# Reordering the prologue of a two-layer modulated backbone: the scale's pieces first, the shift's columns as separate short products

### Which function is being tuned?

```python
def _trunk_layer(x, mod, lp, ctx):
    sh1, sc1, g1, sh2, sc2, g2 = jnp.split(mod, N_MOD, axis=-1)
    h = _rms_norm(x, lp['norm1_g']) * (1 + sc1) + sh1
    proj = h @ lp['w_in']
    ...
    x = x + g1 * mix
    h2 = _rms_norm(x, lp['norm2_g']) * (1 + sc2) + sh2
    x = x + g2 * (jnp.square(jax.nn.relu(h2 @ lp['w_ff1'])) @ lp['w_ff2'])
```

### What does the change do?

Transfers: the scale's pieces 4 to 7 come first, the constants K, the tokens X and the first weight chunk are moved up among them, and the shift's pieces 0 to 3 follow. TensorE multiplies four pieces before the first tile and four between the first and second tile. The first two tiles run on 320 columns in both halves; behind the second, `shift_columns` makes their products with the shift, 24 matmuls of two columns for each tile. ACT's and DVE's shift steps move behind the norm, and DVE's split of the first weight chunk moves from the seventh piece to the third. Before, a buffer of its own served each piece; now too, with buffers 0 to 7.

```diff
-            return nc.vector.tensor_tensor(MOD[:, lo:hi, :], bank(7)[:, 0:2 * (hi - lo)]...
+            c = 2 * lo if hi <= 2 * KT else 0
+            return nc.vector.tensor_tensor(MOD[:, lo:hi, :], bank(7)[:, c:c + 2 * (hi - lo)]...
...
-        pro_buf = [4, 5, 6, 7, 8, 0, 1, 2]
+        pro_buf = [4, 5, 6, 7, 0, 1, 2, 3]
+        pro_seq = [4, 5, 6, 7, 0, 1, 2, 3]
...
+                    if j == 1:
+                        sp.dma_start(K[:, :], t["K"]).then_inc(k_in, 16)
                     if j == 2:
-                        sp.dma_start(K[:, :], t["K"]).then_inc(k_in, 16)
-                    if j == 3:
                         sp.dma_start(X[:, :, :, :], t["xT"]).then_inc(x_in, 16)
+                        sp.dma_start(RAW[0][:, :], t["ws"][0]).then_inc(raw_in[0], 16)
                     if j == 6:
-                        sp.dma_start(RAW[0][:, :], t["ws"][0]).then_inc(raw_in[0], 16)
-                    sp.dma_start(ADA[pro_buf[j]][:, :, :], t["ada"][0, j]).then_inc(pro_in[j], 16)
-                sp.dma_start(RAW[1][:, :], t["ws"][1]).then_inc(raw_in[1], 16)
+                        sp.dma_start(RAW[1][:, :], t["ws"][1]).then_inc(raw_in[1], 16)
+                    sp.dma_start(ADA[pro_buf[j]][:, :, :], t["ada"][0, pro_seq[j]]).then_inc(pro_in[j], 16)
...
-                shift_hi(0)
                 for k in range(KT):
                     norm_hi(0, k)
...
+                        if j == 0 and l == 0:
+                            act.wait_ge(pro_mod, 3)
+                            shift_hi(0)
...
-                for j in range(8):
+                def pro_row(j):
...
-                    if j == 6:
+                for j in range(4):
+                    if j == 2:
                         split_lo(0)
-                dve.wait_ge(pro_tr, 8)
+                    pro_row(j)
+                dve.wait_ge(pro_tr, 4)
                 dve.wait_ge(setup, 32)
-                ada_bias(0, 2 * KT, VA[:, 0:2 * KT]).then_inc(pro_mod, 1)
+                ada_bias(KT, 2 * KT, VA[:, KT:2 * KT]).then_inc(pro_mod, 1)
                 dve.wait_ge(pro_mod, 1)
                 ada_gain(0, KT, VA[:, 2 * KT:3 * KT]).then_inc(pro_mod, 1)
-                shift_lo(0)
                 dve.wait_ge(pro_mod, 2)
                 for k in range(KT):
                     norm_lo(0, k)
+                for j in range(4, 8):
+                    pro_row(j)
+                dve.wait_ge(pro_tr, 8)
+                ada_bias(0, KT, VA[:, 0:KT]).then_inc(pro_mod, 1)
+                dve.wait_ge(pro_mod, 3)
+                shift_lo(0)
...
+                def shift_columns(j):
+                    for k in range(KT):
+                        cols = slice(k * CH + j * P, k * CH + (j + 1) * P)
+                        for n, (w, m) in enumerate(((HI[0], HH), (HI[0], HL), (LO[0], HH))):
+                            last = pe.matmul(bank(2 * j)[:, HT:W1], w[:, cols], m[:, k, 0, HT:W1],
+                                             start=(k + n == 0), stop=(k == KT - 1 and n == 2))
+                    last.then_inc(S["w_mm"], 1)
+                pro_half(0)
+                for j in range(1, 4):
+                    pro_half(j)
+                    pro_turn(j - 1)
+                pro_turn(3)
...
-                    pe.wait_ge(S["h_sl"], 2 * l + 1)
+                    if l:
+                        pe.wait_ge(S["h_sl"], 2 * l + 1)
                     for j in range(PT_):
-                        wstat(t0 + j, g0 + j // 2, HH, HL, W1, S["h_lo"], 16 * l, 2 * l if j == 1 else None)
+                        early = l == 0 and j < 2
+                        wstat(t0 + j, g0 + j // 2, HH, HL, HT if early else W1, S["h_lo"], 16 * l, 2 * l if j == 1 else None,
+                              signal=not early)
+                        if early and j == 0:
+                            pro_half(4)
+                            for n in range(5, 8):
+                                pro_half(n)
+                                pro_turn(n - 1)
+                            pro_turn(7)
+                        if early and j == 1:
+                            pe.wait_ge(S["h_sl"], 1)
+                            shift_columns(0)
+                            shift_columns(1)
```

More of the change, by code:

```diff
@@ L338, in ada_bias @@
         def ada_bias(lo, hi, vec):
-            return nc.vector.tensor_tensor(MOD[:, lo:hi, :], bank(7)[:, 0:2 * (hi - lo)].rearrange("p (j g) -> p j g", g=2),
+            c = 2 * lo if hi <= 2 * KT else 0
+            return nc.vector.tensor_tensor(MOD[:, lo:hi, :], bank(7)[:, c:c + 2 * (hi - lo)].rearrange("p (j g) -> p j g", g=2),
                                            vec.unsqueeze(2).broadcast_to([P, hi - lo, 2]), ALU.add)
@@ L391, in _ @@
                         refill(0)
-                        sp.wait_ge(pro_mm, 8)
                     else:
@@ L399, in _ @@
                     sp.dma_start(ROW[:, :], t["row"][l].partition_broadcast(P)).then_inc(S["par_in"], 16)
+                    if l == 0:
+                        sp.wait_ge(pro_mm, 8)
                     ada_load(0)
@@ L1407, in _, with wstat @@
             def _(pe):
-                def wstat(tile, g, mh, ml, n, lo, c, norm=None, tail=None, half=None):
+                def wstat(tile, g, mh, ml, n, lo, c, norm=None, tail=None, half=None, signal=True):
                     s, u = g % 2, tile % 2
@@ L1429, in wstat @@
                                                  start=(k == 0 and f), stop=(k == KT - 1 and e_))
-                    last.then_inc(S["w_mm"], 1)
+                    if signal:
+                        last.then_inc(S["w_mm"], 1)
                 def norm_sums(q):
@@ L1444, in norm_turn, with pro_half, pro_turn @@
                     last.then_inc(nrb, 1)
[L1446 to L1453, removed]
+                def pro_half(j):
+                    pe.wait_ge(pro_in[j], 16)
                     if j:
                         pe.wait_ge(pro_ev, j)
-                        ada_turn(pe, MODB[(j - 1) % 2], j - 1).then_inc(pro_tr, 1)
+                    ada_half(pe, pro_buf[j], j).then_inc(pro_mm, 1)
+                def pro_turn(j):
+                    pe.wait_ge(pro_ev, j + 1)
+                    if j == 0:
+                        pe.wait_ge(k_in, 16)
+                    ada_turn(pe, MODB[j % 2], pro_seq[j]).then_inc(pro_tr, 1)
+                def shift_columns(j):
[4 more added lines that the diff above has]
+                                             start=(k + n == 0), stop=(k == KT - 1 and n == 2))
+                    last.then_inc(S["w_mm"], 1)
+                pe.wait_ge(silu_c, 1)
+                pro_half(0)
[3 more added lines that the diff above has]
+                pro_turn(3)
                 used = [0] * 4
```

### Where does the old version spend its time?

One profiled execution on the slowest core, in us unless ns is written; L12 is line 12 of the kernel. 1 busy time (PEld: TensorE's weight loads), 2 busy tenths in 40 slices (PEclk: granted clock), 3 DMA queues, 4 the chain that ended last, 5 costly groups with the idle time before them and its releaser, 6 DMA issues. The chain is left out here.

```text
span 2017.4 us, 33494 instructions
## 1 busy us (share of the span) xinstructions
PE 1895.6 (94%) x14599; PEld 1777.9 (88%) x14599; DVE 932.7 (46%) x1404; ACT 675.0 (33%) x1041; POOL 455.1 (23%) x334
## 2 busy tenths in 40 slices
PE   5999999887999999999999999987789999999996
PEld 3999976676999999999999999667789999999996
DVE  3455665576633223232555466557665232332323
ACT  2454246422332231313335432662223313131221
POOL 4000010253431130402430000104434304031244
PEclk7999999898999999999999999998989999999998
DMA  8445120101142222121254432100021221212111
GB/s 341 147 154 175 64 69 1 38 1 59 63 188 84 105 84 84 63 80 68 84 200 167 134 122 74 27 6 34 2 99 66 81 84 64 84 63 84 66 60 53
DMA packets 45634, 177.65 MB, mean 88 GB/s; under 512 B 21072, under 2 KB 22864, under 8 KB 26032
## 3 DMA queue, kind: packets, MB, share of 16 engines
q1 hardware_dynamic: 43952, 174.02, 24.1%
q10 hardware_dynamic: 1536, 1.48, 0.2%
HBM read 166.72 MB, written 8.68 MB: 87 GB/s over the span
## 5 line engine op out<-in xcount | busy, mean ns | idle before, releaser
L1428 PE MATMUL PS<-HH,HI 128*128 128x322 f32 (+1 forms) x1792 | 421.3, 316 | 5.2 <-DVE HL L945 5.2
L1428 PE MATMUL PS<-HL,HI 128*128 128x322 f32 (+1 forms) x1792 | 415.7, 313 | 0.0
L1428 PE MATMUL PS<-HH,LO 128*128 128x322 f32 (+1 forms) x1792 | 414.6, 313 | 0.0
L613 ACT CAST HI<-RAW 128x2048 fp32r<-128x2048 f32 x96 | 182.8, 1904 | 530.8 <-PE PS L1428 496.1
L1428 PEld LDWEIGHTS PS<-HH,HI 128*128 128x128 f32 x1792 | 304.0, 191 | 9.5 <-issue 9.4
L1428 PEld LDWEIGHTS PS<-HH,LO 128*128 128x128 f32 x1792 | 306.4, 192 | 0.0
L1428 PEld LDWEIGHTS PS<-HL,HI 128*128 128x128 f32 x1792 | 305.8, 192 | 0.0
L1428 PE MATMUL PS<-FH,HI 128*128 128x320 f32 x1280 | 293.1, 310 | 1.4 <-DVE FLO L1324 1.4
L1428 PE MATMUL PS<-FH,LO 128*128 128x320 f32 x1280 | 291.3, 309 | 0.0
L938 DVE TENSOR_TENSOR LO<-RAW,HI 128x2048 fp32r<-128x2048 f32 x96 | 232.5, 2422 | 106.1 <-ACT HI L613 106.1
L1428 PE MATMUL PS<-FL,HI 128*128 128x320 f32 x1152 | 262.4, 309 | 0.0
(11 more groups left out here) (274 smaller groups left out, 2283.0 us busy)
## 6 DMA issues: line engine op xcount, KB each, us to landing
RAW<-ws SPq DMA_DIRECT2D x96, 1024.0 KB, 4.8
ADA<-ada SPq DMA_DIRECT2D x48, 1024.0 KB, 5.0
X<-xT SPq DMA_DIRECT2D x1, 2560.0 KB, 15.9
X<-xT SPq DMA_DIRECT2D x2, 1280.0 KB, 5.7
xs<-X SPq DMA_DIRECT2D x1, 2560.0 KB, 8.4
X<-xs SPq DMA_DIRECT2D x2, 1280.0 KB, 5.5
yT<-YB SPq DMA_DIRECT2D x8, 320.0 KB, 2.2
ROT<-rot SPq DMA_DIRECT2D x2, 1024.0 KB, 4.8
```

What stands on the lines that cost most here:

```text
L613: nc.scalar.copy(HI[g % 2][:, :], RAW[g % 2][:, :]).then_inc(hi_ready, 1)
L1428: last = pe.matmul(bank(2 * u + a)[:, 0:e], w[:, cols], m[:, a, 0:e], start=(k == 0 and f), stop=(k == KT - 1 and e_))
```

### What were the times without the change?

| | before |
|---|---|
| median of 3 runs | 2023.76 us (2022.51 to 2023.80) |
| the profiled execution's own time | 2019.22 us |
| its span | 2017.4 us |
| mean granted TensorE clock | 0.974 |
| busy, share of the span: PE, DVE, ACT, POOL | 94%, 46%, 33%, 23% |
| busy in the first 40 us: PE, DVE, ACT, POOL | 20.75, 6.78, 3.60, 19.12 us |
| granted clock at 10 to 20, 20 to 30, 30 to 40, 40 to 50, 50 to 55 us | 1.00, 0.60, 0.50, 0.54, 1.00 |

### What was expected?

TensorE was taken as the limit, with the third tile's start deciding. Terms -2.2 (earlier first tile), +7.3 (pieces) and +4.3 (short products) gave 9.4 us slower, tempered to 8: 2032 us, range 2021 to 2038.

### What happened to the run time?

Slower: a run takes 0.58% more time than it did.

| | before | after |
|---|---|---|
| median | 2022.51 us of 5 runs | 2034.81 us of 5 runs (2031.29 to 2037.41) |
| ratio after to before | | 1.0058, 95% interval 1.0040 to 1.0076 |
| span of the profiled execution | 2017.4 us | 2031.0 us |

The changed kernel is slower, by 12.3 us in the medians. The first group is from TensorE's timeline of the kernel after, the lines that answer to the earlier trace rows: start, length, engine, line, operation, and in brackets the idle time before.

What follows compares the result with a forecast made beforehand.

Steps and rivals of the forecast that it cites:

- The norm begins about 31 us, some 10 us earlier: Before the first tile: the fourth scale piece lands near 25 us, so the norm begins about 31, some 10 us earlier.
- If VectorE's low parts of the normalised data and GpSimd's sums of squares alternate: First tile: seven low parts each wait some 1.4 us; tile ends near 51.7 instead of 53.9, only 2 us gained.
- The four pieces of the shift between the tiles cost 7.3 us: Between first and second tile: four pieces and turns, four times 1.07 plus 0.61 and a bubble, add 7.3 us.
- The 48 short products cost 4.3 us, at most 5.6: Shift's columns of the first two tiles: ten one-column records took 1.17 us, so at most 5.6; 4.3 taken.
- Sum 9.4 us, tempered to 8: Whole kernel: -2.2 + 7.3 + 4.3 = 9.4 us slower, tempered to 8 because alternation was seen on few operations.
- the doubt about turns: First tile: VectorE and GpSimd alternating was seen on few operations only, so the 9.4 us sum was tempered to 8.
- The strongest counter-case: First tile ends near 41.7 us, 12.2 earlier; short products 2.8 us, pieces 7.3; total 2021.7 us. No separate chance given.

Runs made afterwards that it cites:

- the six kernels: Kernel before (2022.51 us), changed kernel (2034.81), and the changed kernel with GpSimd pause (2029.16), one short product per tile (2026.42), no shift pieces (2022.83), pause plus one product (2019.29).
- both kernels that held GpSimd's sums back: Changed kernel with GpSimd's sums paused after the fifth slice until the low parts are made: alone 2029.16 us; also with one short product per tile, 2019.29 us.

### Why the change made the kernel slower, and which steps of the forecast held

**The main cause.** The changed kernel took 2034.81 us in place of 2022.51 because moving work out of the prologue put more on TensorE's path behind the first tile's start than the earlier start gained. The first tile did start 10.6 us earlier, at 34.24 us in place of 44.88. Against it stand three costs on TensorE's path, all paid before the third tile is done. Counted along the two traces: the first tile takes 14.8 us in place of 9.2 (+5.6), the four pieces of the shift with their turns to features stand between two tiles (+7.2), and the 48 two-column products that make the shift's columns take 5.65 us and leave the clock at half for the matmuls behind them (+0.9 and +1.9). That sums to 10.6 us late behind the third tile (81.83 against 71.31, 10.5). The 7.2 us of the pieces were before in a stretch in which TensorE waited for transfers anyway (4.75 and 1.44 us at two of its pieces), and the shift's columns rode on matmuls of 322 columns, where two columns in 322 are all they add: the second tile took 7.89 us with them and 7.73 without.

**The norm begins about 31 us, some 10 us earlier.** Right: ScalarE's first high part started at 30.82 us in place of 41.23.

**If VectorE's low parts of the normalised data and GpSimd's sums of squares alternate, the low parts end near 48.5 and the first tile, at half clock, near 51.7.** The mechanism is right, and shown: with GpSimd's sums held back until the low parts were made, the 16 low parts took 7.63 us in place of 14.72, from the same start, and the first tile ended at 43.11 in place of 49.05. The size was too large: six GpSimd operations and not seven fell among the low parts, which lost 7.1 us to them, 1.2 and not 1.4 us for each; the low parts ended at 46.66 and the tile at 49.05, so 5.0 us of the gain survived, where 2.2 were forecast. The half clock is right too: until 45.8 us the pairs of products followed each other every 0.53 us, in place of 0.30 at full clock, while the column of the granted clock read 1.00. The Trainium skill says, in "SBUF — State Buffer", section "Who interferes with whom", that a VectorE instruction with two inputs in SBUF contends with a GpSimd instruction that reads SBUF. In its section "Summary: rules for kernel authors" it says that the second one to issue is then blocked until the first finishes. The traces agree: the low parts have two tensors as inputs, and lost 7.1 us to six GpSimd operations of 1.6 us.

**The four pieces of the shift between the tiles cost 7.3 us.** Right: 7.2 in the trace (49.05 to 56.24), and with the pieces loaded but not multiplied the column sums that follow them started 7.2 us sooner (49.02).

**The 48 short products cost 4.3 us, at most 5.6.** This is the step that failed. In themselves they took 5.65 us, 0.118 each on average (0.11 at full clock, 0.21 for the last three, at half clock), which is the bound read from the one-column products (ten in 1.17 us); taking less than the bound had no row behind it. And the sum had no term for the clock: it fell to 0.50 near the end of the short products and cost another 2.8 us. With 46 of the 48 left out the clock stayed at 1.00 through the second and third tile, and the kernel took 2026.42 us, 8.4 less.

**Sum 9.4 us, tempered to 8.** The two misses nearly cancelled: 2.8 too much on the first tile, 1.3 and 2.8 too little on the short products. So it is in part luck that the measured 2034.81 us lies 2.8 us from the forecast 2032. The traces give 10.5 us behind the third tile, so tempering went the wrong way; the doubt about turns, its reason, was unfounded. The offset stays between 10.5 and 10.8 us through the whole first layer. In the second layer, between 1160 and 1480 us, it grows to 13.5; the change touches nothing there, and the profiled execution of before (2019.22 us) was 3.3 us quicker than its median. What differs in that stretch is the granted clock: added up from windows of 2 us, it stood at half for some 24 us before and some 31 after, and 7 us more at half clock can cost up to 3.4. Between 100 and 1160 us the same sum lies anywhere between 31 and 44 us in the profiled executions of the six kernels, though no edit touches that stretch; so the total of one execution can carry some microseconds that the edit did not make.

**The strongest counter-case, VectorE keeping GpSimd out (2021.7 us),** did not occur in this kernel. Forced, by holding GpSimd's sums back until the low parts were made, it gave 2029.16 us: the first tile ended 5.9 us sooner than in the changed kernel, but behind the third tile 3.2 of them were lost again to a clock that fell twice. The short products took 8.1 us there, where the counter-case had 2.8.

**What stays open.** The same four pieces were followed by a half clock within the second tile in both kernels that held GpSimd's sums back, and by none in the changed kernel and the one with 46 short products left out. Where all 48 short products were made, the half clock that began among them lasted some 3.4 us (without the pieces), 6.8 (the changed kernel) and 10.2 (GpSimd's sums held back), each read from one execution. What decides this was not tried, and one cost taken away therefore does not give back exactly its own length.

### What carries over to other kernels?

Before moving work out of a prologue, ask what the prologue's idle engine was doing for nothing: products made while TensorE waits for transfers cost no time here, and the same products between two tiles cost their full length (7.2 us). A start that comes earlier meets what used to be finished by then; here GpSimd's sums, in turns with VectorE, took back 5.9 of 10.6 us (the first tile ended at 49.05 us, and at 43.11 with the sums held back). Splitting two columns off a wide matmul trades almost nothing for a full product per weight tile (48 times 0.118 us), and the granted clock behind such a stretch has to be in the sum.

### What did the runs show of the hardware?

The granted clock fell from 1.00 to 0.50 while the records showed TensorE busy for 2.00 of every 2.00 us, in 48 products of two columns with a weight load each; with 46 of them left out it stayed at 1.00 through the same stretch. So the busy share of the profile does not tell whether the clock will hold. Nor does the column of the granted clock show every half clock: in the first tile it read 1.00 while pairs of products followed each other every 0.53 us, the pace that they have where it reads 0.50. Between VectorE and GpSimd the turns were strict: GpSimd's operations of 1.25 to 1.57 us, when alone, stood at 1.55 to 1.58 among the low parts, about 1 us more for all six, while VectorE's mean rose from 0.48 us (7.63 for 16) to 0.92 (14.72 for 16), 7.1 us more, so most of the waiting fell on VectorE.
